# Weight sums of a seven-product scheme: two of four made by adding DMA transfers instead of VectorE

## The chip, the cores and the metric

The kernel runs on one core of a Trainium2 chip. The metric is device time in microseconds (us) of one execution. A core has five engines with instruction queues of their own: TensorE (PE, with its weight loads as PEld), VectorE (DVE), ScalarE (ACT), GpSimd (POOL) and SyncE (SP). Each works through its queue in order and waits for the others on semaphores. SP and GpSimd issue the DMA transfers here, on one queue each (q1 and q0 in the profile), and 16 DMA engines move the bytes of both.

## The reference

Two transformer layers on 256 tokens of 2048 numbers, in float32. The part that the change touches is the feed-forward network at the end of the second layer:

```
hf = rms_norm(x, g_ffn)
gg, uu = jnp.split(hf @ w_gu, 2, axis=-1)        # w_gu: 2048 x 11264, so gate and up have 5632 columns each
return x + (jax.nn.silu(gg) * uu) @ w_down       # w_down: 5632 x 2048
```

## The kernel before

Every product of float32 matrices is made of three matmuls: an operand is split into hi (rounded to the matmul's format) and lo (the remainder), and hi x hi, hi x lo and lo x hi are added up in PSUM. The activations wait in SBUF as hi and lo, turned so that the contraction lies on the partitions. The weights stream through: SP loads chunks of 1 MB (four tiles of 128 rows by 512 columns) into four slots of `raw`, and a chunk is worked off in two steps of two tiles each. For each step s, `split_hi` on ACT copies raw to hi (L503) and `split_lo` on DVE subtracts hi from raw (L518); both run three steps ahead of PE (`LEAD`), in four slots. An ordinary step is twelve matmuls of 512 columns, two token halves by two tiles by three (`gemm`, L439 to L441). SP loads a chunk into a slot when the chunk that was there has its lo splits done (`load`).

Gate and up are worked off in groups of 512 columns, eleven of each, in two parts of six and five (`PARTS`), with the down product of each part behind it. In group i (i >= 1) twelve of the sixteen row tiles are multiplied in the ordinary way (groups `fg` and `fu`, six steps each, positions j = 0 to 5). The other four tiles, 8 to 11, go through the seven-product scheme, group `fs`, ahead of them: the four tiles of gate and up form a 2 x 2 block matrix, with the row pairs 8, 9 and 10, 11 as its rows and gate and up as its columns, and the tokens are split in halves, so that seven products of 6 matmuls take the place of eight. For that, sums of weights are needed. With b11, b21 for gate (first and second row pair) and b12, b22 for up, `weight_sum` on DVE makes, in place or in the small buffers `ws1` and `ws2`:

- t = 0: ws1 = b12 - b11, t = 1: b12 = b22 - b12, t = 2: ws2 = b22 - ws1, t = 3: b21 = b21 - ws2.

`sums_for` puts these at the positions 5, 4, 3 and 1 steps before the group's first product, behind that position's lo split, and behind the hidden lo pair where that is there. The products' steps j = 0 to 6 take raw (b11), raw (b21 as loaded), ws1, raw (the b12 sum), ws2, raw (the b21 sum) and raw (b22) as weights, and `split_hi` waits on `s_sums` for those that are sums. The token halves have sums of their own, `token_sums`, made once (L2907 to L2910), and the products' results are put together by `product_banks` on DVE.

The hidden columns of group i - 1 (silu(gate) x up) are made while group i runs: `ups` on DVE adds the last up products at the second product of group i, `hidden_rows` and `hidden_squares` follow in fg, and GpSimd turns them through DRAM: eight writes of `hb` (L1001), and when these have landed, one load into `hnT` (L1005). ACT and DVE split hnT in fu at j = 4 (L2090, L2999: the hidden lo pair). GpSimd's queue holds nothing else in this stage.

Of the kernel before, what the change touches and what calls it, by code (L numbers as in the profile page):

```python
# [29 lines left out]
P = 128  # L30
ALU = mybir.AluOpType
# [11 lines left out]
NG = 512  # L43
STEP = 2
CHUNK = 4
LEAD = 3
NSLOT = 4
NRAW = 4
# [28 lines left out]
def stack_kernel(nc, a, out):  # L77
# [5 lines left out]
    groups = []  # L83
# [8 lines left out]
    TILES7 = tuple(range(8, 12))  # L92
# [35 lines left out]
    PARTS = ((0, 6), (6, 5))  # L128
# [22 lines left out]
    G = {g["name"]: g for g in groups}  # L151
# [18 lines left out]
    for g in groups:  # L170
# [5 lines left out]
        for c in range(g["kt"] // CHUNK):  # L176
            k = g["k0"] + CHUNK * c
            if g["name"][:2] in ("fg", "fu"):
                k = g["tiles"][CHUNK * c]
            if g["w"] is w_out:  # L180
                k = (k + KT // 2) % KT
# [10 lines left out]
    chunk_of_step, half_of_step, product_of, sums_before = {}, {}, {}, {}  # L192
# [4 lines left out]
    nulls = []  # L197
    for n, g in enumerate([g for g in groups if "cols" in g]):
        g["n7"] = n
        for j, (col, half, sums) in enumerate(((0, 0, 0), (0, 1, 0), (0, 0, 1), (1, 0, 2), (0, 0, 3), (0, 1, 4), (1, 1, 0))):  # L200
            step = g["s0"] + j
            chunk_of_step[step], half_of_step[step], product_of[step] = g["c0"] + col, half, (g, j)
            if sums:
                sums_before[step] = 4 * n + sums
        nulls.append(g["s0"] + len(SEVEN))
    n_steps = at_step
    step_cols = [g["n"] for g in groups for _ in range(g["ns"])]
# [1 line left out]
    with ExitStack() as ctx:  # L209
        def sem(name):  # L210
            return ctx.enter_context(nc.semaphore(name))
# [11 lines left out]
        raw = put("raw", 0, [P, NRAW, CHUNK * NG])  # L223
# [22 lines left out]
        cols = const("cols", [P, 197])  # L246
# [18 lines left out]
        ps_m = [ctx.enter_context(nc.psum_tensor(f"ps_m{i}", [P, NG], F32)) for i in range(4)]  # L265
# [8 lines left out]
        s_lo = sem("lo_ready")  # L274
# [27 lines left out]
        def wait_raw(e, chunk, later=None):  # L302
            turns = 0 if later is None else plus(later, 16 * later[1] // (CHUNK // STEP * NRAW))
            in_halves = sum("halves" in ch for ch in chunks[chunk % NRAW:chunk + 1:NRAW])
            e.wait_ge(s_raw[chunk % NRAW], 16 * (chunk // NRAW + 1 + in_halves) + turns)

        def step_view(buf, s):
            n = step_cols[s]
            return buf[:, s % NSLOT, :STEP * n]

        def raw_view(s):
            c, n = chunk_of_step[s], step_cols[s]
            if s in product_of and product_of[s][1] in (2, 4):
                return (ws1 if product_of[s][1] == 2 else ws2)[:]
            half = half_of_step[s] * STEP * n
            return raw[:, c % NRAW, half:half + STEP * n]

        def steps_done(s):
            return 2 if s + 1 in nulls else 1
# [170 lines left out]
        def split_hi(act, s, later=None):  # L490
            if s >= n_steps or s in nulls:
                return
            if s == 0:
                for k, done in ((0, s_first_hi), (1, s_hi)):
                    act.wait_ge(s_first[k], 32)
                    act.copy(step_view(hi, s)[:, k * NG:(k + 1) * NG], raw_view(s)[:, k * NG:(k + 1) * NG]).then_inc(done, 1)
                return
            wait_raw(act, chunk_of_step[s], later)
            if s >= NSLOT:
                act.wait_ge(s_used, s - NSLOT + 1 + plus_steps(later))  # L500
            if s in sums_before:
                act.wait_ge(s_sums, sums_before[s])
            act.copy(step_view(hi, s), raw_view(s)).then_inc(s_hi, steps_done(s))  # L503

        def split_lo(dve, s, later=None):
# [14 lines left out]

        def weight_sum(dve, i, t):
            g = G[f"fs{i}"]
            b, n = g["s0"], 4 * g["n7"]
            b11, b21, b12, b22 = [raw[:, (g["c0"] + col) % NRAW, h * STEP * NG:(h + 1) * STEP * NG]
                                  for col in range(2) for h in range(2)]
            if t == 0:
                wait_raw(dve, g["c0"])
                wait_raw(dve, g["c0"] + 1)
                dve.tensor_tensor(ws1[:], b12, b11, ALU.subtract).then_inc(s_sums, 1)
            if t == 1:  # L530
                dve.tensor_tensor(b12, b22, b12, ALU.subtract).then_inc(s_sums, 1)
            if t == 2:
                dve.wait_ge(s_sums, n + 1)
                dve.wait_ge(s_tsl, 1)
                dve.tensor_tensor(ws2[:], b22, ws1[:], ALU.subtract).then_inc(s_sums, 1)
            if t == 3:
                dve.wait_ge(s_lo, b + 2)
                dve.wait_ge(s_sums, n + 3)
                dve.tensor_tensor(b21, b21, ws2[:], ALU.subtract).then_inc(s_sums, 1)

        bias_groups = ["kv", "ag0", "ag1", "wo0", "wo1", "wo2", "wo3"]
        bias_used = sem("output_bias_added")
# [163 lines left out]
        sg = put("sg", 160, [P, TT, NG])  # L706
        hn = put("hn", 164, [P, TT, NG])
# [11 lines left out]
        ts = put("ts", 200, [P, 4, STEP, P])  # L719
        ws1 = put("ws1", small_at["bias"], [P, STEP * NG])  # L720
        ws2 = put("ws2", 200, [P, STEP * NG])
        s_sums = sem("weight_sums_made")
        s_ts = sem("token_sums_made")
        s_tsh = sem("token_sums_hi")
        s_tsl = sem("token_sums_lo")
        s_q1 = sem("first_product_copied")
        s_q = sem("product_banks_evacuated")
# [160 lines left out]
        def _(pool):  # L888
            k = [0]
# [103 lines left out]
            for i in range(2):  # L993
                pool.wait_ge(s_fw[i], 16 * 4 * TT)
                pool.dma_start(fT[i][:].rearrange("p k t -> p (k t)"),
                               turned3[i].rearrange("b r k t a c -> (b r) (k t a c)")).then_inc(s_fr[i], 16)
            for i in range(FF // NG):
                pool.wait_ge(s_hb, i + 1)
                for q in range(4):
                    for t in range(TT):  # L1000
                        pool.dma_start(turned[:, :, :, t, q, :].rearrange("b r k c -> r k b c"),  # L1001
                                       hb[32 * q:32 * q + 32, t, :].rearrange("r (k b c) -> r k b c", k=4, b=4)
                                       ).then_inc(s_hw, 16)
                pool.wait_ge(s_hw, 16 * 4 * TT * (i + 1))
                pool.dma_start(hnT[:].rearrange("p k t -> p (k t)"), turned.rearrange("b r k t a c -> (b r) (k t a c)")  # L1005
                               ).then_inc(s_hr, 16)

        WINDOW_CONSTS = 7
        POOL_CONSTS = 19
# [1135 lines left out]
        def _(dve):  # L2145
            def link(ins):
                n_dve[0] += 1
                ins.then_inc(s_dve, 1)
                dve.wait_ge(s_dve, n_dve[0])
# [224 lines left out]
            for j in range(4):  # L2374
                g = G[f"wo{j}"]
                c = slice(j * NG, (j + 1) * NG)
# [5 lines left out]
                b = bias_slot(dve, g["name"])  # L2382
# [34 lines left out]
            first = G["mk"]["s0"]  # L2417
# [193 lines left out]
            g = G["glq0"]  # L2611
# [8 lines left out]
            for i in range(4):  # L2620
                t, kv = i // KVH, i % KVH
# [11 lines left out]
            for i in range(4, 31):  # L2633
# [14 lines left out]
                if i == 16:  # L2648
                    dve.wait_ge(s_t2c, 14)
                    g = G["lar0"]  # L2650
# [79 lines left out]
            g = G["lr1"]  # L2730
# [7 lines left out]
            for i in range(4):  # L2738
                t, hp = divmod(i, 2)
# [97 lines left out]
            g = G["mv"]  # L2837
# [63 lines left out]
            def token_sums():  # L2901
                for k in range(CHUNK):
                    last = dve.tensor_scalar(fT[0][:, k, :], fT[0][:, k, :], cols[:, GF + 8 + k:GF + 9 + k], None, ALU.mult)
                link(last)
                x11, x12, x21, x22 = [fT[0][:, STEP * h:STEP * (h + 1), t * P:(t + 1) * P] for t in range(TT)
                                      for h in range(2)]
                link(dve.tensor_tensor(ts[:, 0], x21, x22, ALU.add))  # L2907
                dve.tensor_tensor(ts[:, 2], x11, x21, ALU.subtract)
                link(dve.tensor_tensor(ts[:, 1], ts[:, 0], x11, ALU.subtract))
                dve.tensor_tensor(ts[:, 3], x12, ts[:, 1], ALU.subtract).then_inc(s_ts, 1)  # L2910

            def token_sums_lo():
                dve.wait_ge(s_tsh, 1)
# [3 lines left out]
            def product_banks(i):  # L2917
                dve.wait_ge(s_q1, G[f"fs{i}"]["n7"] + 1)
                link(dve.tensor_tensor(hn[:, 0, :], sg[:, 0, :], ps_m[2][:], ALU.add))
                link(dve.tensor_tensor(sg[:, 1, :], hn[:, 0, :], ps_m[3][:], ALU.add))  # L2920
                dve.tensor_tensor(hn[:, 0, :], hn[:, 0, :], ps_m[1][:], ALU.add)
                dve.tensor_tensor(hn[:, 1, :], sg[:, 1, :], ps_m[1][:], ALU.add).then_inc(s_q, 1)

            def gate_rows(i):
                g = G[f"fg{i}"]
# [64 lines left out]

            def sums_for(i, p):
                before = G[f"fs{i}"]["s0"] - p
                if before in (5, 4, 3, 1):
                    weight_sum(dve, i, (5, 4, 3, 1).index(before))

            def hidden_lo(i, src_hi, dst, later=None):
                dve.wait_ge(s_guh, i + 1 + plus(later, 1))
# [6 lines left out]
            for part, (g0, n) in enumerate(PARTS):  # L3004
                for i in range(g0, g0 + n):
                    gate_up(i, i - 1 if i > g0 else None)
                first = G[down[part][0]]["s0"]
# [5 lines left out]
                for i in range(4):  # L3013
                    g = G[f"fd{part}{i}"]
# [10 lines left out]
            for t in range(TT):  # L3025
# [4 lines left out]
                for h in range(2):  # L3030
                    c = slice(3 * NG + h * T, 3 * NG + (h + 1) * T)
# [28 lines left out]
```

## Time and profile before

| | before |
|---|---|
| median of 3 runs | 1591.07 us (1589.91 to 1591.91) |
| the profiled execution | 1591.21 us, span 1589.0 us |
| PE busy | 1580.1 us, 99% of the span |
| DVE busy | 1195.3 us, 75% |
| ACT busy | 817.3 us, 51% |
| POOL busy | 160.3 us, 10% |
| DMA | 331.21 MB, mean 208 GB/s |

The span is the time from the first to the last instruction of one execution that the hardware profiler recorded; the time of the execution has some 2 us around it. Matmuls overlap in the records: each is shown with 0.39 us, but one starts every 0.227. A row of the timeline gives start, duration, engine, line, operation and how many are merged into it; brackets say how long the engine was idle before and what released it.

### The profile page before, as it was taken

To read this page: it belongs to the slowest core of one execution; us is meant where nothing else is said; L and a number is where in the kernel's file an instruction comes from. 1 tells how busy PE (TensorE), PEld (TensorE's weight loads), DVE (VectorE), ACT (ScalarE), POOL (GpSimd) and SP (SyncE) were. 2 spreads that over 40 slices of the span, in tenths; PEclk is the share of its full clock that TensorE was granted. 3 is DMA by queue.
4 is the path that set the end of the run, shared out by engine and by line. 5 is a ranking of instruction groups with operands and counts; after the bars stand their busy time and mean duration, and the time that the engine had idled before them with its cause. 6 is when DMAs were issued, how large, how long until landed. Compare 5 with 4: busy or idle time off the path is not lost.

```text
span 1589.0 us, 22923 instructions
## 1 busy us (share of the span) xinstructions
PE 1580.1 (99%) x8735; PEld 1342.0 (84%) x8735; DVE 1195.3 (75%) x1664; ACT 817.3 (51%) x1122; POOL 160.3 (10%) x245
## 2 busy tenths in 40 slices
PE   9999999999999999999999999999999999999999
PEld 9999889888877888788888888888888888888887
DVE  5999898789765786976667788888654678887653
ACT  4446664655534654664455745555443445555432
POOL 3000000310100142000002111110200001111100
PEclk9999999999999999999999999999999999999999
DMA  9655445698676585448654666666765467766663
GB/s 336 202 176 179 142 157 167 185 312 295 202 265 210 147 261 187 136 157 281 226 169 152 218 226 224 225 221 217 242 207 186 158 212 238 239 233 219 222 200 106
DMA packets 177418, 331.21 MB, mean 208 GB/s; under 512 B 8899, under 2 KB 45041, under 8 KB 176160
## 3 DMA queue, kind: packets, MB, share of 16 engines
q1 hardware_dynamic: 167184, 298.05, 56.7%
q0 software_dynamic: 10128, 31.72, 6.4%
q8 instruction: 70, 1.15, 0.3%
q14 instruction: 36, 0.29, 0.1%
HBM read 312.95 MB, written 16.78 MB: 208 GB/s over the span
## 4 chain that ended last, share of the span: by engine, by line
PE 97%; issue 1%; DVE 1%; DMA 1%; POOL 0%; SPq 0%; ACT 0%; DVEq 0%; POOLq 0%
PE ps_g L439 24%; PE ps_g L441 24%; PE ps_g L440 24%; PE ps_g L485 4%; PE ps_g L486 4%; PE ps_g L487 4%; PE ps_m L1606 1%; PE ps_m L1607 1%; PE ps_m L1608 1%; PE ps_m L361 1%; PE ps_g L1606 1%; PE ps_g L1607 1%; PE ps_g L1608 1%; PE ps_m L1228 1%; PE ps_m L1087 0%
## 5 line engine op out<-in xcount | busy, mean ns | idle before, releaser
L503 ACT CAST hi<-raw 128x1024 fp32r<-128x1024 f32 (+3 forms) x561 | 570.0, 1020 | 647.9 <-PE ps_g L441 520.3
L518 DVE TENSOR_TENSOR lo<-raw,hi 128x1024 fp32r<-128x1024 f32 (+3 forms) x561 | 660.9, 1185 | 310.6 <-ACT hi L503 302.1
L439 PE MATMUL ps_g<-hi,aH 128*128 128x512 f32 (+3 forms) x1216 | 467.1, 384 | 0.0
L441 PE MATMUL ps_g<-hi,aL 128*128 128x512 f32 (+3 forms) x1216 | 457.5, 376 | 0.0
L440 PE MATMUL ps_g<-lo,aH 128*128 128x512 f32 (+3 forms) x1216 | 457.2, 376 | 0.0
L439 PEld LDWEIGHTS ps_g<-hi,aH 128*128 128x128 f32 x1216 | 228.7, 188 | 44.5 <-issue 4.9
L441 PEld LDWEIGHTS ps_g<-hi,aL 128*128 128x128 f32 x1216 | 228.6, 188 | 42.6
L440 PEld LDWEIGHTS ps_g<-lo,aH 128*128 128x128 f32 x1216 | 228.9, 188 | 39.2
L485 PE MATMUL ps_g<-aH,hi 128*128 128x256 f32 x512 | 147.0, 287 | 0.8 <-DVE lo L512 0.6
L487 PE MATMUL ps_g<-aH,lo 128*128 128x256 f32 x512 | 144.8, 283 | 0.0
L486 PE MATMUL ps_g<-aL,hi 128*128 128x256 f32 x512 | 144.8, 283 | 0.0
L439 PE MATMUL ps_g<-hi,guH 128*128 128x512 f32 x336 | 130.7, 389 | 0.0
L440 PE MATMUL ps_g<-lo,guH 128*128 128x512 f32 x336 | 130.7, 389 | 0.0
L441 PE MATMUL ps_g<-hi,guL 128*128 128x512 f32 x336 | 130.7, 389 | 0.0
L1001 POOL DMA_DIRECT2D turned<-hb x88 | 64.5, 741 | 497.7 <-DVE hb L2954 497.7
L2221 DVE SCALAR_TENSOR_TENSOR cT<-hT,convw,cT 128x256 f32<-128x256 f32 x240 | 100.8, 478 | 0.0
L485 PEld LDWEIGHTS ps_g<-aH,hi 128*128 128x128 f32 x512 | 98.1, 192 | 2.4 <-issue 1.5
L486 PEld LDWEIGHTS ps_g<-aL,hi 128*128 128x128 f32 x512 | 98.1, 192 | 0.0
L487 PEld LDWEIGHTS ps_g<-aH,lo 128*128 128x128 f32 x512 | 98.1, 192 | 0.0
L439 PEld LDWEIGHTS ps_g<-hi,guH 128*128 128x128 f32 x336 | 63.1, 188 | 13.2
L441 PEld LDWEIGHTS ps_g<-hi,guL 128*128 128x128 f32 x336 | 63.1, 188 | 13.1
L440 PEld LDWEIGHTS ps_g<-lo,guH 128*128 128x128 f32 x336 | 63.1, 188 | 13.0
(474 smaller groups left out, 1801.9 us busy)
## 6 DMA issues: line engine op xcount, KB each, us to landing
raw<-in_w_gu_dram SPq DMA_DIRECT2D x88, 1024.0 KB, 5.8
raw<-in_w_in_dram SPq DMA_DIRECT2D x60, 1024.0 KB, 5.2
raw<-in_w_down_dram SPq DMA_DIRECT2D x44, 1024.0 KB, 5.1
raw<-in_w_out_dram SPq DMA_DIRECT2D x32, 1024.0 KB, 5.3
raw<-in_w_in_dram SPq DMA_DIRECT2D x42, 512.0 KB, 4.9
raw<-in_w_ck_dram SPq DMA_DIRECT2D x8, 1024.0 KB, 5.6
raw<-in_w_cv_dram SPq DMA_DIRECT2D x8, 1024.0 KB, 5.4
turned<-hb POOLq DMA_DIRECT2D x88, 64.0 KB, 4.5
```

Source lines behind the costliest of these rows:

```text
L439: pe.matmul(dst, xh, wh, start=first, stop=False)
L440: pe.matmul(dst, xh, wl, start=False, stop=False)
L441: last = pe.matmul(dst, xl, wh, start=False, stop=final)
L485: pe.matmul(dst, wh, aH[:, kk, :], start=first and ct % 2 == 0, stop=False)
L486: pe.matmul(dst, wh, aL[:, kk, :], start=False, stop=False)
L487: last = pe.matmul(dst, wl, aH[:, kk, :], start=False, stop=final and ct % 2 == 1)
L503: act.copy(step_view(hi, s), raw_view(s)).then_inc(s_hi, steps_done(s))
L518: dve.tensor_tensor(step_view(lo, s), raw_view(s), step_view(hi, s).bitcast(F32), ALU.subtract).then_inc(s_lo, steps_done(s))
L1001: pool.dma_start(turned[:, :, :, t, q, :].rearrange("b r k c -> r k b c"), hb[32 * q:32 * q + 32, t, :].rearrange("r (k b c) -> r k b c", ...
L1606: pe.matmul(dst[:], xh, wh, start=(k == 0), stop=False)
L1607: pe.matmul(dst[:], xh, wl, start=False, stop=False)
L2221: dve.scalar_tensor_tensor(out=cT[:, ct, :], in0=src, scalar=w, in1=cT[:, ct, :], op0=ALU.mult, op1=ALU.add).then_inc(s_conv, 1)
```

## The change

The third and fourth product change places in the list, and two of the four sums are no longer made by DVE. All are additions now:

- third = b12 + b22, in `ws1`, made by GpSimd: a copy of the first row pair of up from DRAM into ws1, and when this has landed, a transfer of the second row pair with `accum_op=ALU.add`.
- t1 = b12 + b11, in the raw slot of up, made by GpSimd: when the slot's weights have landed, a transfer of gate's first row pair from DRAM that is added to them.
- ws2 = b22 + t1 and b21 = b21 + ws2, made by DVE, two positions and one position before the group's first product. The first of them waits for t1's semaphore.

The products' steps j = 2, 3, 4 and 5 now take raw (t1), ws1 (third), ws2 and raw (b21). ACT's `split_hi` waits for the landing of t1 at j = 2 and of the third sum at j = 3. The signs turn in one token sum, in another and in `product_banks`. GpSimd makes the sums of fs1 ahead of its loop over the hidden blocks; those of group i + 2 stand behind hnT's load of block i; those of fs6 and fs7 both behind block 5.

```diff
-        for j, (col, half, sums) in enumerate(((0, 0, 0), (0, 1, 0), (0, 0, 1), (1, 0, 2), (0, 0, 3), (0, 1, 4), (1, 1, 0))):
+        for j, (col, half, sums) in enumerate(((0, 0, 0), (0, 1, 0), (1, 0, 0), (1, 0, 0), (1, 0, 1), (0, 1, 2), (1, 1, 0))):
...
+            if s in product_of and product_of[s][1] == 2:
+                act.wait_ge(s_t1, 16 * (product_of[s][0]["n7"] + 1))
+            if s in product_of and product_of[s][1] == 3:
+                act.wait_ge(s_t3, 32 * (product_of[s][0]["n7"] + 1))
             act.copy(step_view(hi, s), raw_view(s)).then_inc(s_hi, steps_done(s))
...
             if t == 0:
-                wait_raw(dve, g["c0"])
                 wait_raw(dve, g["c0"] + 1)
-                dve.tensor_tensor(ws1[:], b12, b11, ALU.subtract).then_inc(s_sums, 1)
+                dve.wait_ge(s_t1, 16 * (g["n7"] + 1))
+                dve.wait_ge(s_tsl, 1)
+                dve.tensor_tensor(ws2[:], b22, t1, ALU.add).then_inc(s_sums, 1)
             if t == 1:
-                dve.tensor_tensor(b12, b22, b12, ALU.subtract).then_inc(s_sums, 1)
-            if t == 2:
+                dve.wait_ge(s_lo, b + 2)
                 dve.wait_ge(s_sums, n + 1)
-                dve.wait_ge(s_tsl, 1)
-                dve.tensor_tensor(ws2[:], b22, ws1[:], ALU.subtract).then_inc(s_sums, 1)
-            if t == 3:
-                dve.wait_ge(s_lo, b + 2)
-                dve.wait_ge(s_sums, n + 3)
-                dve.tensor_tensor(b21, b21, ws2[:], ALU.subtract).then_inc(s_sums, 1)
+                dve.tensor_tensor(b21, b21, ws2[:], ALU.add).then_inc(s_sums, 1)
...
+            def landed_sums(g):
+                n, c = g["n7"], g["c0"] + 1
+                gate, up = [g["w"].rearrange("(k p) n -> p k n", p=P)[:, TILES7[0]:TILES7[0] + CHUNK, col:col + NG]
+                            for col in g["cols"]]
+                third = ws1[:].rearrange("p (k n) -> p k n", k=STEP)
+                first = raw[:, c % NRAW, 0:STEP * NG].rearrange("p (k n) -> p k n", k=STEP)
+                if n == 0:
+                    pool.wait_ge(s_ts, 1)
+                else:
+                    pool.wait_ge(s_lo, sevens[n - 1]["s0"] + 4)
+                pool.dma_start(third, up[:, 0:STEP]).then_inc(s_t3, 16)
+                pool.wait_ge(s_t3, 32 * n + 16)
+                pool.dma_start(third, up[:, STEP:CHUNK], accum_op=ALU.add).then_inc(s_t3, 16)
+                wait_raw(pool, c)
+                pool.dma_start(first, gate[:, 0:STEP], accum_op=ALU.add).then_inc(s_t1, 16)
+
+            landed_sums(G["fs1"])
...
+                if i in ends[:1]:
+                    landed_sums(G[f"fs{i + 1}"])
+                    landed_sums(G[f"fs{i + 2}"])
+                if i + 1 not in ends and i not in ends:
+                    landed_sums(G[f"fs{i + 2}"])
...
-                link(dve.tensor_tensor(ts[:, 0], x21, x22, ALU.add))
+                link(dve.tensor_tensor(ts[:, 0], x21, x22, ALU.subtract))
...
-                dve.tensor_tensor(ts[:, 3], x12, ts[:, 1], ALU.subtract).then_inc(s_ts, 1)
+                dve.tensor_tensor(ts[:, 3], x12, ts[:, 1], ALU.add).then_inc(s_ts, 1)
...
-                dve.tensor_tensor(hn[:, 0, :], hn[:, 0, :], ps_m[1][:], ALU.add)
-                dve.tensor_tensor(hn[:, 1, :], sg[:, 1, :], ps_m[1][:], ALU.add).then_inc(s_q, 1)
+                dve.tensor_tensor(hn[:, 0, :], ps_m[1][:], hn[:, 0, :], ALU.subtract)
+                dve.tensor_tensor(hn[:, 1, :], ps_m[1][:], sg[:, 1, :], ALU.subtract).then_inc(s_q, 1)
...
-                if before in (5, 4, 3, 1):
-                    weight_sum(dve, i, (5, 4, 3, 1).index(before))
+                if before in (2, 1):
+                    weight_sum(dve, i, (2, 1).index(before))
```

DVE's queue around the beginning of group fs3, with the semaphores that an instruction waits for. ws_179 is ws1, ws_180 is ws2, guL the hidden lo pair, and the addition to hn is `ups`. Before:

```order
L529 TENSOR_TENSOR ws_179<-raw 128x1024 [waits raw_landed1,raw_landed0]
L518 TENSOR_TENSOR lo<-raw,hi 128x1024 [waits steps_multiplied,hi_ready]
L531 TENSOR_TENSOR raw<-raw 128x1024
L518 TENSOR_TENSOR lo<-raw,hi 128x1024 [waits steps_multiplied,hi_ready]
L535 TENSOR_TENSOR ws_180<-raw,ws_179 128x1024 [waits token_sums_lo,weight_sums_made]
L518 TENSOR_TENSOR lo<-raw,hi 128x1024 [waits steps_multiplied,hi_ready]
L2999 TENSOR_TENSOR guL<-hnT,guH 128x512 [waits hidden_operand_hi]
L2999 TENSOR_TENSOR guL<-hnT,guH 128x512
L518 TENSOR_TENSOR lo<-ws_179,hi 128x1024 [waits steps_multiplied,hi_ready]
L539 TENSOR_TENSOR raw<-raw,ws_180 128x1024 [waits weight_sums_made,lo_ready]
L518 TENSOR_TENSOR lo<-raw,hi 128x1024 [waits steps_multiplied,hi_ready]
L518 TENSOR_TENSOR lo<-ws_180,hi 128x1024 [waits steps_multiplied,hi_ready]
```

And in the changed kernel:

```order
L522 TENSOR_TENSOR lo<-raw,hi 128x1024 [waits steps_multiplied,hi_ready] x4
L3024 TENSOR_TENSOR guL<-hnT,guH 128x512 [waits hidden_operand_hi]
L3024 TENSOR_TENSOR guL<-hnT,guH 128x512
L534 TENSOR_TENSOR ws_180<-raw 128x1024 [waits token_sums_lo,first_weight_sum_landed,raw_landed1]
L522 TENSOR_TENSOR lo<-raw,hi 128x1024 [waits steps_multiplied,hi_ready]
L538 TENSOR_TENSOR raw<-raw,ws_180 128x1024 [waits weight_sums_made,lo_ready]
L522 TENSOR_TENSOR lo<-ws_179,hi 128x1024 [waits steps_multiplied,hi_ready]
L522 TENSOR_TENSOR lo<-ws_180,hi 128x1024 [waits steps_multiplied,hi_ready]
L2965 TENSOR_TENSOR hn<-hn,ps_g 128x512 [waits steps_multiplied]
L2965 TENSOR_TENSOR hn<-hn,ps_g 128x512
L522 TENSOR_TENSOR lo<-raw,hi 128x1024 [waits steps_multiplied,hi_ready] x6
```

Two sums are gone, the ws2 sum has moved behind the hidden lo pair, one lo split before the third product's, and it now waits for a transfer.

GpSimd's queue for one hidden block, before:

```order
L1001 DMA turned<-hb 128x4x32 [waits hidden_blocks_transposed]
L1001 DMA turned<-hb 128x4x32 x7
L1005 DMA hnT<-turned 128x1024 [waits hidden_blocks_stored]
```

And in the changed kernel:

```order
L1021 DMA turned<-hb 128x4x32 [waits hidden_blocks_transposed]
L1021 DMA turned<-hb 128x4x32 x7
L1025 DMA hnT<-turned 128x1024 [waits hidden_blocks_stored]
L1008 DMA ws_179<-in_w_gu_dram 128x2x512 [waits lo_ready]
L1010 DMA ws_179<-in_w_gu_dram 128x2x512 [waits third_weight_sum_landed]
L1012 DMA raw<-in_w_gu_dram 128x2x512 [waits raw_landed1]
```

Three transfers stand behind hnT's load, the second after the landing of the first, the third after the landing of the up weights.

## Rows read from the trace of the kernel before

**Rows 1.** The page, busy time and share of the span by engine

```profile
PE 1580.1 (99%) x8735; PEld 1342.0 (84%) x8735; DVE 1195.3 (75%) x1664; ACT 817.3 (51%) x1122; POOL 160.3 (10%) x245
```

**Rows 2.** Busy time by stretch: PE, PEld, DVE, ACT, POOL, clock, DMA share, GB/s

```profile
885.00:1585.00 700.00, 700.00 (x3088) 578.03 (x3087) 502.82 (x513) 344.48 (x361) 70.64 (x99) 1.00 0.63 210
```

**Rows 3.** What PE waited for, the longest: us in total, times, longest

```profile
PE ps_m L1275 <- DVE yn L2629: 1.6, 2, 1.2
```

**Rows 4.** Timeline of PE: first products of fs1, fs3, fs10, and fs3's sixth

```profile
923.69 0.39 PE L1606 MATMUL ps_m<-hi,aH 128*128 128x512 f32 x1
...
1008.19 0.39 PE L1606 MATMUL ps_m<-hi,aH 128*128 128x512 f32 x1
...
1014.99 0.39 PE L1606 MATMUL ps_g<-hi,aH 128*128 128x512 f32 x1
...
1434.61 0.39 PE L1606 MATMUL ps_m<-hi,aH 128*128 128x512 f32 x1
```

**Rows 5.** Timeline of DVE around the beginning of fs3

```profile
1004.09 1.23 DVE L518 TENSOR_TENSOR lo<-raw,hi 128x1024 fp32r<-128x1024 f32 x1 [0.36 <-ACT hi L503]
1005.23 1.29 DVE L2999 TENSOR_TENSOR guL<-hnT,guH 128x512 fp32r<-128x512 f32 x2
1006.80 1.23 DVE L518 TENSOR_TENSOR lo<-ws,hi 128x1024 fp32r<-128x1024 f32 x1 [0.28 <-ACT hi L503]
1007.94 1.22 DVE L539 TENSOR_TENSOR raw<-raw,ws 128x1024 f32<-128x1024 f32 x1
1009.52 1.23 DVE L518 TENSOR_TENSOR lo<-raw,hi 128x1024 fp32r<-128x1024 f32 x1 [0.36 <-ACT hi L503]
1010.88 1.23 DVE L518 TENSOR_TENSOR lo<-ws,hi 128x1024 fp32r<-128x1024 f32 x1
1012.03 1.28 DVE L2940 TENSOR_TENSOR hn<-hn,ps_g 128x512 f32<-128x512 f32 x2
1013.22 2.35 DVE L518 TENSOR_TENSOR lo<-raw,hi 128x1024 fp32r<-128x1024 f32 x2
```

**Rows 6.** A weight sum on DVE: ns min/median/max, first and last start

```profile
L535 DVE TENSOR_TENSOR ws<-raw,ws x10: 1215/1218/1220, 919.2 to 1428.9; 128x1024 f32<-128x1024 f32 x10
```

**Rows 7.** Timeline of GpSimd in gate and up

```profile
951.54 0.56 POOL L1005 DMA_DIRECT2D hnT<-turned  x1 [5.49 <-DMA turned<-hb]
...
991.69 0.56 POOL L1005 DMA_DIRECT2D hnT<-turned  x1 [2.57 <-DMA turned<-hb]
1025.50 5.87 POOL L1001 DMA_DIRECT2D turned<-hb  x8 [33.26 <-DVE hb L2954]
1035.05 0.56 POOL L1005 DMA_DIRECT2D hnT<-turned  x1 [3.68 <-DMA turned<-hb]
...
1325.08 5.88 POOL L1001 DMA_DIRECT2D turned<-hb  x8 [174.00 <-DVE hb L2954]
1333.66 0.56 POOL L1005 DMA_DIRECT2D hnT<-turned  x1 [2.71 <-DMA turned<-hb]
```

**Rows 8.** hnT's eleven loads of 512 KB, from issue to landing

```profile
DMA to landing us min/median/max: 3.9/4.7/6.1
```

**Rows 9.** What the DMA engines moved from 985 to 1010 us, 40 slices

```profile
GB/s 213 184 357 383 396 403 348 236 79 29 108 344 396 406 426 406 334 95 170 338 354 360 262 75 52 105 151 351 410 406 315 16 0 0 0 0 0 0 0 0
```

**Rows 10.** Timeline of SP: three loads of weights ahead of fs3

```profile
990.07 0.37 SPq L836 DMA_DIRECT2D raw<-in_w_gu_dram  x1
...
994.46 0.37 SPq L836 DMA_DIRECT2D raw<-in_w_gu_dram  x1
...
999.90 0.37 SPq L836 DMA_DIRECT2D raw<-in_w_gu_dram  x1
```

**Rows 11.** Packets, MB and share by queue, 746 to 750 us (q0 GpSimd, q1 SP)

```profile
q0 software_dynamic: 104, 1.44, 87.3%
q1 hardware_dynamic: 103, 0.21, 15.4%
```

**Rows 12.** Timeline of DVE: the last of the token sums

```profile
910.87 0.42 DVE L2910 TENSOR_TENSOR ts<-fT,ts 128x256 f32<-128x256 f32 x1
```

More of the change, by code:

```diff
@@ L203, in stack_kernel @@
             if sums:
-                sums_before[step] = 4 * n + sums
+                sums_before[step] = 2 * n + sums
         nulls.append(g["s0"] + len(SEVEN))
@@ L312, in raw_view @@
             c, n = chunk_of_step[s], step_cols[s]
-            if s in product_of and product_of[s][1] in (2, 4):
-                return (ws1 if product_of[s][1] == 2 else ws2)[:]
+            if s in product_of and product_of[s][1] in (3, 4):
+                return (ws1 if product_of[s][1] == 3 else ws2)[:]
             half = half_of_step[s] * STEP * n
@@ L522, in weight_sum @@
             g = G[f"fs{i}"]
-            b, n = g["s0"], 4 * g["n7"]
-            b11, b21, b12, b22 = [raw[:, (g["c0"] + col) % NRAW, h * STEP * NG:(h + 1) * STEP * NG]
-                                  for col in range(2) for h in range(2)]
+            b, n = g["s0"], 2 * g["n7"]
+            b11, b21, t1, b22 = [raw[:, (g["c0"] + col) % NRAW, h * STEP * NG:(h + 1) * STEP * NG]
+                                 for col in range(2) for h in range(2)]
             if t == 0:
-                wait_raw(dve, g["c0"])
                 wait_raw(dve, g["c0"] + 1)
-                dve.tensor_tensor(ws1[:], b12, b11, ALU.subtract).then_inc(s_sums, 1)
+                dve.wait_ge(s_t1, 16 * (g["n7"] + 1))
+                dve.wait_ge(s_tsl, 1)
+                dve.tensor_tensor(ws2[:], b22, t1, ALU.add).then_inc(s_sums, 1)
             if t == 1:
-                dve.tensor_tensor(b12, b22, b12, ALU.subtract).then_inc(s_sums, 1)
-            if t == 2:
+                dve.wait_ge(s_lo, b + 2)
                 dve.wait_ge(s_sums, n + 1)
-                dve.wait_ge(s_tsl, 1)
-                dve.tensor_tensor(ws2[:], b22, ws1[:], ALU.subtract).then_inc(s_sums, 1)
-            if t == 3:
-                dve.wait_ge(s_lo, b + 2)
-                dve.wait_ge(s_sums, n + 3)
-                dve.tensor_tensor(b21, b21, ws2[:], ALU.subtract).then_inc(s_sums, 1)
+                dve.tensor_tensor(b21, b21, ws2[:], ALU.add).then_inc(s_sums, 1)
         bias_groups = ["kv", "ag0", "ag1", "wo0", "wo1", "wo2", "wo3"]
@@ L722, in stack_kernel @@
         s_sums = sem("weight_sums_made")
+        s_t1 = sem("first_weight_sum_landed")
+        s_t3 = sem("third_weight_sum_landed")
         s_ts = sem("token_sums_made")
@@ L996, in _ @@
                                turned3[i].rearrange("b r k t a c -> (b r) (k t a c)")).then_inc(s_fr[i], 16)
+            def landed_sums(g):
[13 more added lines that the diff above has]
+                pool.dma_start(first, gate[:, 0:STEP], accum_op=ALU.add).then_inc(s_t1, 16)
+            sevens = [g for g in groups if "cols" in g]
+            ends = [g0 + n - 1 for g0, n in PARTS]
+            landed_sums(G["fs1"])
             for i in range(FF // NG):
```

## Prediction

> **What bounds the kernel now.** I read the page's busy shares first: PE is busy 99% of the span [rows 1]. The table by stretches narrows that to the stage of the change, gate, up and down from 885 to 1585 us: PE 700.00 us busy of 700.00, at granted clock 1.00, beside DVE 502.82 and ACT 344.48 [rows 2]. The list of what PE waited for, over the whole span, has its longest entry at 1.6 us, on another line than this stage's products [rows 3]. So here PE is not waiting for DVE, and time that DVE saves has nobody who collects it. A gain can't come from there; what can change is whether some operand now comes too late for PE.
>
> So the question is one of slack. I write S for the moment at which PE begins the seven products of a column group: 1008.19 us for fs3, the group that I follow [rows 4]. Groups are 42.25 us apart within a part of the loop: fs1 begins at 923.69, two periods before fs3, and fs10 at 1434.61 [rows 4]. A product lasts 1.36 us, half of an ordinary step (the first starts at 1008.19, the sixth at 1014.99, five products later) [rows 4], while DVE's share of a step, one lo split, still takes 1.23 [rows 5]. In this stretch DVE therefore runs nearly without a pause, and lo of the sixth product starts at 1013.22, so it is ready at 1014.45, 0.54 us before PE needs it [rows 4, 5].
>
> **Part by part: the arithmetic.** Of four sums of 1.22 us on DVE two go [rows 6]: 2 x 1.22 x 10 groups = 24.4 us of DVE. By rows 2 nothing waits for them, so I enter 0. The turned signs in the token sums and the product banks keep count and shape of their instructions: 0. PE's order is the same as before.
>
> **Part by part: the new deadline.** The sum ws2 = b22 + t1 stands on DVE between the hidden lo pair and lo of the third product, and it waits for the transfer that makes t1. Everything behind it on DVE stands in line: lo of products three to six, the b21 sum and the gate/up addition; ACT's hi of the third product waits for the same transfer, and all later hi splits behind it. If ws2's sum starts at y, back-to-back starts are 1.14 us apart (lo at 1004.09, the next at 1005.23) [rows 5], so lo3, b21, lo4 and lo5 follow, the addition starts at y + 5 x 1.14 = y + 5.70 and takes 1.19 to the next start, and lo of the sixth product starts at y + 6.89 and is ready at y + 8.12. PE wants it at 1014.99, so y may be 1006.87 at the latest, which is S - 1.3. Without any wait y would be 1006.42 (1005.23 + 1.19, behind the hidden pair), and the product still has 0.45 us to spare. The other products allow more (the fourth 0.75 us, the fifth 0.97). So t1 has to land by S - 1.3; each us after that is a us of PE, once per group.
>
> **Part by part: when t1 lands.** GpSimd issues three transfers of 512 KB behind hnT's load: a copy for the third sum, after its landing an adding one, and right behind that the adding one for t1. Issues cost 0.56 us of GpSimd [rows 7] and hide nothing else: the next hidden block comes at S + 17 (1025.50 in the group of 1008.19) [rows 7]. hnT itself is ahead of them in the queue and is not held.
> - hnT is issued at S - 14.4 for fs2 (951.54), S - 16.5 for fs3 (991.69), S - 15.4 for fs4 (1035.05) and alike for fs5, and S - 16.5 for fs8 (1333.66, fs8 beginning two periods before fs10) and alike for fs9 and fs10 [rows 7].
> - A 512 KB load from that queue lands 3.9 to 6.1 us after its issue [rows 8]. The engines move some 400 GB/s in a burst (396 to 426 in the slices) [rows 9], so 512 KB are 1.3 us and the fixed part is 3.9 - 1.3 = 2.6.
> - Loads of weights go on beside it: they are issued at S - 18.1, S - 13.7 and S - 8.3 (990.07, 994.46, 999.90) [rows 10], 1 MB or 2.6 us of the engines each. How the queues share shows at 746 to 750: with both loaded, 104 packets of the one and 103 of the other [rows 11], packet for packet. Gate and up rows have 2 KB in either queue, so neither goes ahead.
> - The copy: 3.9, plus 0.8 for the rest of hnT, plus 1.3 for packets of the load of S - 13.7: 6.0. The adding transfers are then issued at A = hnT + 0.56 + 6.0: S - 7.8 for fs2, S - 8.8 (fs4, fs5), S - 9.9 (fs3, fs8, fs9, fs10). The up weights, issued at S - 18.1, are there before that.
> - fs1 has no hnT ahead, but GpSimd waits for the token sums, which end at 910.87 + 0.42 = 911.29, S - 12.4 [rows 12]; 3.9 + 1.3 later, A = S - 7.2.
> - In fs6 and fs7 GpSimd is idle (174.00 us ahead of 1325.08 [rows 7], which spans the beginning of both), so the transfers go out as soon as the up weights are there, about S - 13: no wait.
>
> The price of an adding transfer is in no row. Its lower end is a plain 512 KB, 1.3 us of the engines; its upper end three passages (source read, destination read, write), 3.9. I take two, 2.6, since a load's one passage is read and write together and an addition reads once more. Then t1 lands at A + 2.6 fixed + 2 x 2.6 for the two transfers + about 2.0 of the 2.6 of the load of S - 8.3, which shares with them: A + 9.8. Against S - 1.3 that is late by 1.2 us in four groups, by 2.3 in two, by 3.3 in fs2 and by 3.9 in fs1: 4.8 + 4.6 + 3.3 + 3.9 = 16.6, with the rounding **17 us**. The profiled execution was 1591.21 (span 1589.0 and 2.2 around it), within 0.2 us of the median 1591.07, so the sum is **1608**.
>
> The Trainium skill speaks on this price: Collectives: The Full Stack, Part 3 (why 7x under link rate), puts a reducing transfer at half the rate of a copy, since it reads two sources, not since the addition costs anything. By it the price would be 2.6 and the sum 17; no run here shows an adding transfer.
>
> **Rivals.**
> 1. *t1 is in time, and nothing changes.* The mechanism: adding costs what a copy costs. t1 then lands at A + 2.6 + 2.6 + about 1.1 of the load = A + 6.3: S - 3.6 in four groups, S - 2.5 in two, S - 1.5 in fs2, S - 0.9 in fs1, so 0 to 1 us of PE, **1591 to 1592**. For it: the fastest 512 KB loads landed in 3.9 [rows 8], and the engines are silent in several slices of this stretch [rows 9]. Against it: the loads of this queue that met weights took up to 6.1 [rows 8]. It decides where the price is under about 1.35 passages (there the sum is still 3 us). The same result follows if the transfers ran at their price alone: copy 3.9, A about S - 12, and two doubled ones land by S - 4. The Trainium skill, DMA: Bandwidth & Descriptors, anatomy of one DMA, gives 2.0 us plus bytes over 436 GB/s, an estimate of 3.2 for 512 KB; the trace has 3.9 at best, so it does not agree.
> 2. *Adding is much slower*, by three passages: t1 at A + 2.6 + 7.8 + 2.6 = A + 13.0; late by 4.4 in four groups, 5.5 in two, 6.5 and 7.1: 42 us, **1633**. For it: nothing but that no row excludes it. Against it: the engines' reads are what fills their time in a load, and an addition adds one read.
> 3. *The queue of GpSimd gets ahead of the weights*, its packets being larger: without the load's 2.0 t1 lands at A + 7.8; late by 0.3 twice, 1.3 and 1.9: 4 us, **1595**. I count it with the forecast as its lower end.
> 4. *Faster*: would need PE to wait today where rows 2 and 3 show no wait.
>
> **How the numbers follow.** What a measurement of this kernel can tell from no change is about 0.2%, 3.2 us. The forecast (price between 1.35 and 2.5 passages, 3 to 30 us, with rival 3 as its lower end; its own range 1594 to 1621) gets 0.50; rival 1 gets 0.34, since the margins are of the size of the scatter of one landing; rival 2 and worse 0.13; an unseen gain 0.03. The range goes from 1590 to 1632: it takes in rival 1 and the forecast and leaves out most of rival 2 and the gain. Faster 0.03, same 0.34, slower 0.63. The time is that of the likeliest case, 1608.
>
> **What would show it.** After the change PE should have waits on the lo split of the third to sixth product, eight times, of 1 to 4 us, longest in fs1 and fs2, none in fs6 and fs7; DVE should be idle before the ws2 sum, released by a DMA; the adding transfers should land some 8 to 10 us after their issue, the copy 5 to 6. If the adding transfers land in under 7 us, rival 1 holds and PE is as full as now. If PE waits elsewhere, for hnT's hi split or for weights, the reasoning on the queues is wrong. If PE is slower per product without any wait, the whole frame is wrong.

## The result, and the profile after

The changed kernel takes **1622.96 us**, median of 5 runs (1622.58 to 1625.83), beside 1590.4 (1589.91 to 1591.91) for the kernel before in the same session: a ratio of 1.0212, 95% interval 1.0201 to 1.0223. That is slower by 32.6 us. The prediction said 1608 in a range of 1590 to 1632: the direction and the place are right, the size is half of what came. It lies above the forecast's own range (1594 to 1621) and inside the stated one only because that reaches towards rival 2. The profiled execution took 1625.83 (span 1624.1), 35 us more than that of before.

The page of the changed kernel, busy time and share of the span by engine (it answers to [rows 1]):

```profile
PE 1592.5 (98%) x8735; PEld 1346.7 (83%) x8735; DVE 1170.9 (72%) x1644; ACT 817.2 (50%) x1122; POOL 192.8 (12%) x275
```

DVE has its 24.4 us less and 20 instructions less, as intended, and the span is longer nevertheless. PE has as many matmuls as before and is busy for 12 us more. What PE waited for, of the changed kernel, the entries on the seven products' lines (us in total, times, longest; it answers to [rows 3], where the longest entry was 1.6 in another stage):

```profile
PE ps_m L1631 <- DVE lo L522: 18.1, 8, 2.8
PE ps_m L1631 <- ACT hi L507: 3.1, 5, 0.7
PE ps_g L1631 <- DVE lo L522: 1.9, 4, 0.5
```

Eight waits on a lo split, 23.1 us with the smaller ones: the mechanism that was forecast. DVE's timeline at the beginning of fs3 shows it; the seven products begin at S = 1016.97 here (it answers to [rows 5]):

```profile
1012.88 1.23 DVE L522 TENSOR_TENSOR lo<-raw,hi 128x1024 fp32r<-128x1024 f32 x1 [1.50 <-ACT hi L507]
1014.02 1.29 DVE L3024 TENSOR_TENSOR guL<-hnT,guH 128x512 fp32r<-128x512 f32 x2
1019.54 1.23 DVE L534 TENSOR_TENSOR ws<-raw 128x1024 f32<-128x1024 f32 x1 [4.24 <-issue]
1020.68 1.22 DVE L522 TENSOR_TENSOR lo<-raw,hi 128x1024 fp32r<-128x1024 f32 x1
1021.82 1.22 DVE L538 TENSOR_TENSOR raw<-raw,ws 128x1024 f32<-128x1024 f32 x1
```

The ws2 sum (L534) stands ready behind the hidden lo pair and starts 4.24 us later, at S + 2.57. "issue" means that the profile names no releaser here; ACT's timeline names it, since its hi of the third product waits for the same transfer:

```profile
1019.56 1.05 ACT L507 CAST hi<-raw 128x1024 fp32r<-128x1024 f32 x1 [5.68 <-DMA raw<-in_w_gu_dram]
```

That is t1's transfer. GpSimd's timeline ahead of the same group (L1025 hnT, L1008 the copy, L1010 the third sum's adding transfer, L1012 t1's):

```profile
1001.62 0.56 POOL L1025 DMA_DIRECT2D hnT<-turned  x1 [3.43 <-DMA turned<-hb]
1002.18 0.72 POOL L1008 DMA_DIRECT2D ws<-in_w_gu_dram  x1
1008.60 1.23 POOL L1010 DMA_DIRECT2D ws<-in_w_gu_dram  x1 [5.70 <-DMA ws<-in_w_gu_dram]
1009.34 1.70 POOL L1012 DMA_DIRECT2D raw<-in_w_gu_dram  x1
```

The adding transfers go out at A = 1008.60, S - 8.4, behind the copy's landing, and DVE can start at A + 10.9. The tables of DMA issues for L1008, L1010 and L1012, in this order: their times from issue to landing over the ten groups.

```profile
DMA to landing us min/median/max: 4.0/5.8/7.5
...
DMA to landing us min/median/max: 5.8/8.4/10.6
...
DMA to landing us min/median/max: 7.4/10.3/11.5
```

The eight groups that wait, each from such rows. "Late" is the start of ws2's sum against the deadline S - 1.3; "lost" is what PE's 42 matmuls of the products took, from S to the first ordinary matmul behind them, beyond a start each 0.227 us:

| group | A - S | ws2's start - A | late | lost |
|---|---|---|---|---|
| fs1 | -7.8 | 10.9 | 4.4 | 5.9 |
| fs2 | -9.2 | 11.5 | 3.6 | 3.8 |
| fs3 | -8.4 | 10.9 | 3.9 | 4.5 |
| fs4 | -8.8 | 11.4 | 4.0 | 4.1 |
| fs5 | -8.6 | 11.2 | 4.0 | 4.2 |
| fs8 | -9.0 | 11.5 | 3.8 | 4.0 |
| fs9 | -7.9 | 11.1 | 4.5 | 5.9 |
| fs10 | -10.1 | 12.4 | 3.5 | 3.8 |
| sum | | | 31.7 | 36.2 |

In fs6 and fs7 the sum starts at S - 3 and the products lose nothing, as in every group of before. The loss of 36.2 us stands against a span that is 35.1 longer (1624.1 against 1589.0), in an execution whose fs1 begins 0.9 earlier than before (922.83 against 923.69 in [rows 4]): all of it stands in these products. This execution is the slowest of the five, 2.9 us above the median; the other four have no trace.

One part of it is no wait. The stretches of 10 us around fs1 and fs3 (length, PE, PEld, DVE, ACT and POOL busy with counts, granted clock, DMA share, GB/s):

```profile
910.00:920.00 10.00, 10.00 (x46) 8.29 (x45) 7.51 (x7) 4.70 (x5) 3.18 (x3) 1.00 0.80 265
920.00:930.00 10.00, 7.29 (x30) 5.71 (x29) 4.08 (x4) 3.41 (x4) 0.00 (x0) 0.89 0.57 102
930.00:940.00 10.00, 10.00 (x36) 7.84 (x35) 8.14 (x9) 5.24 (x6) 0.00 (x0) 0.77 0.47 162
...
1020.00:1030.00 10.00, 7.43 (x26) 5.70 (x27) 9.13 (x10) 5.63 (x7) 0.00 (x0) 0.83 0.11 20
```

From 930 to 940 PE is busy for all 10 us, yet does 36 matmuls instead of 46: the granted clock is at 0.77. PE's timeline of fs1 shows the step:

```profile
922.83 0.39 PE L1631 MATMUL ps_m<-hi,aH 128*128 128x512 f32 x1
...
925.32 0.39 PE L1633 MATMUL ps_g<-hi,aL 128*128 128x512 f32 x1
928.42 0.76 PE L1631 MATMUL ps_m<-hi,tsH 128*128 128x512 f32 x1 [2.71 <-DVE lo L522]
928.99 0.63 PE L1632 MATMUL ps_m<-lo,tsH 128*128 128x512 f32 x1
929.41 0.63 PE L1633 MATMUL ps_m<-hi,tsL 128*128 128x512 f32 x1
...
938.23 0.45 PE L439 MATMUL ps_g<-hi,aH 128*128 128x512 f32 x1
```

After 2.71 us without a matmul the starts are 0.43 apart instead of 0.227, at the lower of the two levels (1.2 GHz instead of 2.4), for 13 matmuls, until 934.5; the granted clock is 0.50 from 928 to 934. The last row is the first matmul behind the products, 15.40 us after S, where 42 x 0.227 are 9.53: the 5.9 of the table. The same 13 follow in fs9 (after 2.81), 8 in fs5 (after 2.27) and 4 in fs3 (after 2.20 and a second pause of 0.51); in fs2, fs4, fs8 and fs10 (1.84 to 2.26, then 0.64 to 0.67) none does.

### The profile page after: what moved, and what is told of

Its sections match the earlier page's. It is cut to its first block, busy times and chain, and to the rows that moved or that the text cites. A ratio compares the mean times of both kernels' runs of the same rounds, so it can differ in the third digit from the quotient of the medians.

```text
span 1624.1 us, 22923 instructions
## 1 busy us (share of the span) xinstructions
PE 1592.5 (98%) x8735; PEld 1346.7 (83%) x8735; DVE 1170.9 (72%) x1644; ACT 817.2 (50%) x1122; POOL 192.8 (12%) x275
## 4 chain that ended last, share of the span: by engine, by line
PE 78%; DMA 8%; issue 5%; DVE 4%; POOL 3%; ACT 1%; SPq 0%; DVEq 0%; ACTq 0%; POOLq 0%
PE ps_g L439 19%; PE ps_g L441 18%; PE ps_g L440 18%; PE ps_g L485 4%; PE ps_g L486 4%; PE ps_g L487 4%; DMA raw<-in_w_gu_dram 3%; DMA ws<-in_w_gu_dram 3%; POOL turned L1021 2%; DVE lo L522 2%; DMA turned<-hb 1%; PE ps_m L361 1%; ACT hi L507 1%; PE ps_m L1631 1%; PE ps_m L1632 1%
```

## Experiments

The theory at this point: t1 is issued some 8 us before S, 0.75 behind A, because a copy has to land ahead of it, and lands 10 us later; each us past the deadline is a us of PE, and DVE's relief has no taker. The rivals: the transfers disturb other loads wherever they go; the form of an adding transfer costs a fixed time rather than bytes; the clock is what costs.

**Only the third sum by transfers.** t1 goes back to DVE, at four steps before the group, and its transfer is gone:

```diff
             if t == 0:
+                wait_raw(dve, g["c0"])
                 wait_raw(dve, g["c0"] + 1)
-                dve.wait_ge(s_t1, 16 * (g["n7"] + 1))
+                dve.tensor_tensor(t1, t1, b11, ALU.add).then_inc(s_sums, 1)
...
-                pool.dma_start(first, gate[:, 0:STEP], accum_op=ALU.add).then_inc(s_t1, 16)
```

> One half of the change: the third sum by GpSimd's transfers as in the changed kernel, t1 by DVE in place, four positions ahead of the group, and ws2 and b21 as in the changed kernel. Theory (t1's landing alone is late): the third sum lands at about S - 1, before its deadline of S + 1.0, and the time is that of before, 1590 to 1593. Rival 2 (ws2 and b21 right ahead of the products overload DVE): 1600 or more, since DVE has one sum more than in the changed kernel and the same two at the same places. Rival 1 (traffic): between, some 1605.

Measured: 1590.29 (1589.21 to 1590.98), ratio 0.9999 (0.9989 to 1.0008). PE waits nowhere in the products. So the third sum, with its copy, its adding transfer and the 12.2 us that it takes from DVE, is worth nothing in either direction, and in the order of the changed kernel t1 is the whole loss.

**The transfers as mere traffic.** The kernel before, with the same transfers at the same moments into spare SBUF that nobody reads (eight groups of the ten; in two of the eight, t1's transfer is a plain copy):

```diff
+                pool.dma_start(third, up[:, 0:STEP]).then_inc(s_t3, 16)
+                pool.wait_ge(s_t3, 32 * m + 16)
+                pool.dma_start(third, up[:, STEP:CHUNK], accum_op=ALU.add).then_inc(s_t3, 16)
...
+                    pool.dma_start(first, gate[:, 0:STEP], accum_op=ALU.add).then_inc(s_t1, 16)
```

> The kernel before with the changed kernel's transfers added in eight groups (fs1 to fs5, fs8 to fs10), copy, adding and adding, at the same places of GpSimd's queue, into spare rows of SBUF that nobody reads (two of the eight t1 transfers are plain copies). DVE makes the four sums as before. Theory: 1590 to 1592, since no operand waits for them and the weights' loads have several us of slack. Rival 1 (traffic on the engines or GpSimd's work slows hnT, the weights or DVE): 1605 or more.

Measured: 1589.9 (1589.38 to 1590.87), ratio 0.9996 (0.9987 to 1.0006), without a wait in the products. The added bytes do delay their neighbours (the weights' loads of gate and up land after 6.7 us in the median, 5.8 before, hnT after 5.1 instead of 4.7), but PE doesn't wait for them. What costs is the dependence on the landing.

**t1 ahead of the third sum's addition.** Both adding transfers stay, in the other order, so that t1 no longer waits for the copy:

```diff
-                pool.wait_ge(s_t3, 32 * n + 16)
-                pool.dma_start(third, up[:, STEP:CHUNK], accum_op=ALU.add).then_inc(s_t3, 16)
                 wait_raw(pool, c)
                 pool.dma_start(first, gate[:, 0:STEP], accum_op=ALU.add).then_inc(s_t1, 16)
+                pool.wait_ge(s_t3, 32 * n + 16)
+                pool.dma_start(third, up[:, STEP:CHUNK], accum_op=ALU.add).then_inc(s_t3, 16)
```

> The changed kernel with two lines of GpSimd's queue exchanged: the adding transfer for t1 is issued ahead of the one that completes the third sum, as soon as the up weights have landed. Theory (the loss is t1's landing behind its deadline of S - 1.3, in eight groups): t1 is issued at about S - 13 and lands by S - 3 even if it takes 10 us; the third sum then lands at about S - 0.6, and its own deadline is S + 1.0 (lo of the fourth product has to start by S + 2.1). So PE waits 0 to 0.5 us per group and the time is 1590 to 1595. Rival 1 (the added traffic slows what is beside it, whoever waits) and rival 2 (the two sums in DVE's queue right ahead of the products are what is late): as slow as the changed kernel, 1615 or more, since traffic and DVE's queue are the same.

Measured: 1595.73 (1591.92 to 1600.03), ratio 1.0035 (1.0021 to 1.0049), 0.7 above the upper end. t1 is in time everywhere; what is left, 7.5 us in the products, is the third sum's addition, now last, which ACT's hi of the fourth product waits for: fs4's goes out at 1047.49, S - 5.5, lands at S + 2.4 and costs 1.6, fs3's at 1001.68, S - 9.0, lands at S + 0.7 and costs nothing. The landing decides, not the issue: fs5's, at S - 9.0 too, lands at S + 1.6 and costs 0.9. So 27 of the 33 us hang on the order of two lines in GpSimd's queue.

**Plain copies in place of the adding ones.** Sizes, queue and waits stay; only the addition is left out:

```diff
-                pool.dma_start(third, up[:, STEP:CHUNK], accum_op=ALU.add).then_inc(s_t3, 16)
+                pool.dma_start(third, up[:, STEP:CHUNK]).then_inc(s_t3, 16)
...
-                pool.dma_start(first, gate[:, 0:STEP], accum_op=ALU.add).then_inc(s_t1, 16)
+                pool.dma_start(first, gate[:, 0:STEP]).then_inc(s_t1, 16)
```

> The changed kernel with both adding transfers as plain copies of the same bytes to the same places (the sums are then not sums: the third and the t1 weights are wrong). It prices the adding. Theory (adding costs the engines more than a copy): t1 lands 6 to 7.5 us after its issue instead of the 10.0 to 11.5 of the changed kernel, at S - 1.8 to S - 0.3, late by 0 to 1 us in eight groups: 1591 to 1600. Rival (the queue behind hnT and the weights' loads make the landing late, adding costs what copying costs): landings stay at 10 and the time at 1618 to 1623.

Measured: 1599.09 (1595.44 to 1600.89), ratio 1.0048 (1.0031 to 1.0065). Its table of DMA issues, the line of t1's transfer (KB each, median us to landing):

```profile
raw<-in_w_gu_dram POOLq DMA_DIRECT2D x10, 512.0 KB, 6.4
```

With the addition the same line reads:

```profile
raw<-in_w_gu_dram POOLq DMA_DIRECT2D x10, 512.0 KB, 10.3
```

DVE starts ws2's sum at A + 7.5 in the mean of the eight groups instead of A + 11.4: the addition costs 3.9 us for the pair. And even without it seven of the eight groups lose, 10.3 us in all, 3.6 of them in fs9, where A is only S - 4.0: the first rival of the prediction had 1591 to 1592 for exactly this price.

What part of this is bytes the packets tell. Packets, MB and share by queue in the changed kernel (q0 GpSimd, q1 SP), at fs3: 1004 to 1006 us, the copies of hnT and ws1; 1009 to 1013, behind A; 1014 to 1018, the adding pair.

```profile
q0 software_dynamic: 196, 0.74, 96.5%
...
q1 hardware_dynamic: 461, 0.93, 82.2%
...
q0 software_dynamic: 411, 0.81, 111.8%
```

Alone, copies move 0.74 MB in 2 us, 370 GB/s, and the adding pair 0.81 MB in 4 us, 203 GB/s, so its 1.05 MB take 5.2 us instead of 2.8: 2.4 of the 3.9. Where the other 1.5 come from, no run shows. And the weights don't merely share: in fs3, right behind A, none of the pair's packets move for four us, only the weights' do. Between t1's issue and its landing SP's queue moves 1.07 to 1.51 MB in each of the eight groups, at least one whole load.

**Half the bytes.** The two adding transfers carry 256 KB each, so half of each sum is left out:

```diff
-                pool.dma_start(third, up[:, STEP:CHUNK], accum_op=ALU.add).then_inc(s_t3, 16)
+                pool.dma_start(third[:, 0:1], up[:, STEP:STEP + 1], accum_op=ALU.add).then_inc(s_t3, 16)
...
-                pool.dma_start(first, gate[:, 0:STEP], accum_op=ALU.add).then_inc(s_t1, 16)
+                pool.dma_start(first[:, 0:1], gate[:, 0:1], accum_op=ALU.add).then_inc(s_t1, 16)
```

> The changed kernel with both adding transfers of half the size, one tile of 256 KB instead of two (half of the third sum and of t1 is then left out of the addition). It tells the fixed part of an adding transfer's landing from the part that goes with its bytes. If the price goes with the bytes (5.2 us of the engines for the pair, and the share of the weights' load beside it): t1 lands 3 to 4 us earlier, about S - 1, and the time is 1592 to 1600. If an adding transfer is slow by a fixed part (each has some 4.5 us instead of a copy's 2.6): t1 lands 0 to 1.5 us earlier, and the time stays at 1611 to 1623.

Measured: 1600.29 (1594.46 to 1602.36), ratio 1.0053 (1.0035 to 1.0071), 0.3 above the upper end of what bytes alone gave. Its line of t1:

```profile
raw<-in_w_gu_dram POOLq DMA_DIRECT2D x10, 256.0 KB, 7.5
```

ws2's sum starts at A + 8.4 instead of A + 11.4. If that is a straight line, the bytes of the pair, with what they share with other loads, take 6.0 of the 11.4 and 5.4 stay whatever the size (an estimate from these two runs).

**PE kept at work while it waits.** Ten matmuls, 2.3 us, into the third product's bank ahead of its wait, in the eight late groups; the product's first matmul overwrites them:

```diff
+                if j == 2 and g["n7"] not in (5, 6):
+                    for _ in range(FILL):
+                        pe.matmul(dst[:], tsH[:, 0, 0, :], aH[:, 0:2, :].rearrange("p k t -> p (k t)"), start=True, stop=True)
```

> The changed kernel with ten matmuls of 512 columns (10 x 0.227 = 2.3 us) into the third product's bank ahead of its wait, in the eight groups that wait; the product's own first matmul starts the bank anew. Theory (PE falls to 1.2 GHz behind the longest waits, which costs about 3 us beyond the late landings: 34.1 us lost against 31.2 of lateness): PE is not idle there, the granted clock stays at 1.00, and the time falls by 2 to 3 us, to 1619 to 1621. Rival A (the fall of the clock has nothing to do with the wait): no change, 1623, and a clock of 0.994. Rival B (what PE does ahead of the product adds to the path): 1630 to 1641.

Measured: 1622.93 (1621.4 to 1627.5), ratio 1.0208 (1.0191 to 1.0225): by its median the same as the changed kernel, and above the 1619 to 1621 expected. Its stretches, as above:

```profile
920.00:930.00 10.00, 9.29 (x40) 7.06 (x39) 4.33 (x4) 3.67 (x4) 0.00 (x0) 1.00 0.52 95
930.00:940.00 10.00, 8.97 (x38) 7.17 (x39) 9.21 (x10) 5.55 (x7) 0.00 (x0) 1.00 0.52 174
```

The clock stays at 1.00, and yet from 930 to 940 PE begins 38 matmuls, two more than before: where it was slow it now waits again, for hi at 930.45 (0.66). Over the eight groups lateness is 30.4 and loss 32.1 (the ten matmuls counted into it): 0.2 to 0.3 us apart in each group. In the changed kernel the two are as close in five groups, fs5 with its 8 slow matmuls among them, but 0.6 apart in fs3 and some 1.4 in fs1 and fs9. So of the 4.5 us by which the loss passed the lateness there (36.2 against 31.7) some 2.8 went with the clock. That is smaller than the spread of this kernel's runs, and the medians are equal, so the time doesn't show it; the profiles do, for one execution each.

**The third sum a period early.** The last run takes the copy out of t1's way without leaving anything out: GpSimd issues the third sum of the next group right behind t1 of this one, as soon as ws1 is free, and only t1 stands behind hnT:

```diff
-            landed_sums(G["fs1"])
+            first_sum("fs1")
+            third_sum("fs1")
+            third_sum("fs2")
...
-                    landed_sums(G[f"fs{i + 2}"])
+                for k in {4: (), 5: (6, 7), 9: (), 10: ()}.get(i, (i + 2,)):
+                    first_sum(f"fs{k}")
+                    if k < 10:
+                        third_sum(f"fs{k + 1}")
```

> All three transfers stay, adding and of full size, but they are issued at other moments: the third sum of the next group (its copy and its adding transfer) goes out right behind t1 of this group, a whole period early, and behind hnT only t1's adding transfer is left, which then has no copy ahead of it to wait for. Theory (the loss is only that t1 is issued some 6.5 us too late, behind a copy's landing, and lands 10 to 11 us after that; DVE's saved 24.4 us are worth nothing): t1, issued at about S - 13 and landing in under 11 us, is there by S - 3; PE doesn't wait in fs2 to fs10 and at most 0 to 2 us in fs1, whose third sum cannot go earlier than the token sums: 1590 to 1593. Rival A (adding transfers disturb the loads of weights and hidden wherever they stand): PE waits for other operands, over 1600. Rival B (the relief of DVE is worth something once t1 is in time): under 1588.

Measured: 1594.04 (1591.94 to 1595.08), ratio 1.002 (1.0011 to 1.0029), 1.0 above the expectation, and all of that in fs1. The one entry of PE's waits above 1.6 us:

```profile
PE ps_m L1639 <- DVE lo L522: 2.2, 1, 2.2
```

DVE's timeline around fs2, S = 969.13 in this run:

```profile
966.17 1.28 DVE L3032 TENSOR_TENSOR guL<-hnT,guH 128x512 fp32r<-128x512 f32 x2
967.38 1.22 DVE L534 TENSOR_TENSOR ws<-raw 128x1024 f32<-128x1024 f32 x1
968.51 1.22 DVE L522 TENSOR_TENSOR lo<-raw,hi 128x1024 fp32r<-128x1024 f32 x1
```

The sum no longer waits: it starts at S - 1.75, right behind the hidden lo pair, as in [rows 5]. From fs2 to fs10 the products lose nothing, as before. Only fs1 pays, 4.0 us: its third sum is added at 919.95, S - 2.9, since that slot is free only after the token sums and the copy then takes 8.9 us, the longest of its ten. And DVE, with its 24.5 us less, gives nothing back: fs2 to fs10 lie 468.66 us apart here (969.13 to 1437.79) and 468.67 before (965.94 to 1434.61, the last in [rows 4], the first a period of 42.25 behind fs1).

## Why the prediction was right, and where it was too small

- **DVE's 24.4 us are worth 0: right, and shown.** Half of it is given in the run with t1 on DVE, all of it in fs2 to fs10 of the last run; both keep the time of before.
- **The deadline S - 1.3, and one us of PE for each us behind it: right, but for 0.2 us.** With the clock at 1.00 the loss is 0.2 to 0.3 us above the lateness in each of the eight groups (32.1 against 30.4), which the prediction had at nothing; in the changed kernel the clock comes on top (36.2 against 31.7).
- **Which groups: right.** Eight wait, fs6 and fs7 don't. That fs1 and fs2 would be the longest was wrong for fs2 (1.90, one of the shortest); fs1 and fs9 lead with 2.7 and 2.8. The groups differ by less than forecast, since hnT now goes out 15 to 16.4 before S in all seven that have one.
- **A, the issue of the adding transfers: nearly right.** It was forecast at S - 9.0 in the mean and is S - 8.7: 0.3 in eight groups, 2.4 us.
- **The price of two passages: held.** The addition was to cost 3.5 us over plain copies (A + 9.8 against A + 6.3) and costs 3.9 (11.4 against 7.5); the bytes of the pair were to take 5.2 us and take 5.2 at the rate of 203 GB/s. The Trainium skill, Collectives: The Full Stack, Part 3 (why 7x under link rate), has a reducing transfer at half a copy's rate; the trace roughly agrees, with 203 GB/s against 370 for copies, and it was used here outside of the collectives that the page speaks of.
- **The terms that were mis-sized are "2.6 fixed" and the "about 2.0" of the weights' load.** The rest of A + 9.8 was a base of A + 6.3 for plain transfers, with the fixed part taken from hnT's loads in [rows 8]; plain transfers measured A + 7.5. The base is 1.2 too small and the addition 0.4, together 1.6 in each of eight groups: 12.5 us. What takes longer shows only in part. One piece is the load of weights: it was to share packet for packet for 2.0 of its 2.6 us, and a whole load or more passed between t1's issue and its landing in every one of the eight groups, so "neither goes ahead" did not hold. Another may be on GpSimd: an adding transfer occupies it for 1.2 us (third) and 1.7 (t1), a plain one for 0.7, where the prediction had entered 0.56 for each and let them hide. That this time delays the landing itself is argued, not shown; no run changed it alone.
- **The clock: missing altogether**, some 2.8 us. The prediction let PE wait and go on at its pace.
- The sum: 16.6 forecast + 2.4 for A (8 x 0.3) + 12.5 for the landing + 1.7 for the deadline + 2.8 for the clock = 36.0, against 36.2 lost in the profile. All errors went the same way, which is why the forecast came out at half.
- **Rival 1 was priced too low.** Its mechanism, adding as cheap as copying, was made in the run with plain copies and gave 1599, not 1591 to 1592. Two things did that. The base is A + 7.5 instead of A + 6.3, which at the forecast's A would be 2.6 us (1.6 in fs1, 1.0 in fs2); and A lay at S - 7.8 in the mean there, 1.2 later than forecast. Its chance of 0.34 rested on both. The estimate of 3.2 us for 512 KB, which the prediction took from the Trainium skill, DMA: Bandwidth & Descriptors, anatomy of one DMA, is further off: copies on this queue beside weights landed after 4.0 at best and 5.8 in the median.
- **Rivals 2 and 3** fell: three passages would have been A + 13, and with the weights out of the way A + 7.8, against A + 11.4.

## What to carry to other kernels

Work that is taken off an engine nobody waits for is worth nothing, and what replaces it has a latency: ask where its landing lies against the consumer's deadline before asking what it saves. Where a landing decides, size it from transfers of the same queue that run beside the same traffic, add what a chain of two costs, and look first whether the chain can be issued a period earlier; here the order of two lines was worth 27 of 33 us, and issuing the chain a period early 29. A range for a landing should take in the larger of its measured times, since each late one is paid and no early one is paid back.

## What the runs showed of the hardware

- An adding transfer from DRAM into SBUF of 512 KB, the second of a pair, landed 10.3 us after its issue (7.4 to 11.5), the same one as a plain copy 6.4 (5.3 to 7.2), and with 256 KB 7.5. GpSimd is occupied for 1.2 to 1.7 us with issuing it and 0.7 for the plain one.
- Alone on the DMA engines, adding transfers moved 203 GB/s (0.81 MB in 411 packets, 1014 to 1018 us) and copies 370 (0.74 MB in 196 packets, 1004 to 1006 us), the first in packets of some 2 KB, the second of some 4 KB.
- After PE had stood for 2.2 to 2.8 us the granted clock fell to the level of 1.2 GHz in four of eight groups, for 4 to 13 matmuls, and not in the others, which had stood for 1.8 to 2.3. In fs1 of the last run it fell after 2.15 us, for 8. Most of that slow time cost nothing, since the next weights were late as well: 38 matmuls at 0.2 us more each are 7.6 us, and what the clock added to the loss is some 2.8.
- The same 512 KB copy landed after 4.0 us in one group and 7.5 in another. Such a scatter is harmless while there is slack, and becomes the spread of the kernel's time when there is none: in one session the kernel before spread over 2 us and the one with t1 first over 8.
